# Opening of a hybrid decoder step: squares on VectorE, bias products behind the norm's sums, second group's weights asked for in the opening

**Profile.** The page is one execution under the profiler, slowest core; times in us unless marked ns, Lnnn a source line. Parts: engine busy times, 40 slices in busy tenths (PEclk is TensorE's granted clock), DMA queues, the critical chain, the costliest instruction groups (busy, mean ns, idle before and its releaser), DMA issues. The chain is left out here.

```text
span 1585.2 us, 22875 instructions
## 1 busy us (share of the span) xinstructions
PE 1412.5 (89%) x7770; PEld 1096.9 (69%) x7770; DVE 810.0 (51%) x2000; ACT 528.2 (33%) x969; POOL 107.4 (7%) x147
## 2 busy tenths in 40 slices
PE   6989999999998789899998998998878799999396
PEld 3868777877877578588776775866645476677285
DVE  2138667756856500323574476368264466555412
ACT  4233344254333210102233243333244244544102
POOL 0011121212112000010000000000000000000000
PEclk7989999999999899899998998999768899999698
DMA  6076456465645245134205214210331475654211
GB/s 181 4 213 194 130 190 190 144 198 169 190 132 189 68 139 135 30 91 114 67 1 121 67 41 109 79 40 22 93 94 46 126 197 148 182 155 135 66 53 54
DMA packets 145288, 182.25 MB, mean 115 GB/s; under 512 B 46996, under 2 KB 108876, under 8 KB 144860
## 3 DMA queue, kind: packets, MB, share of 16 engines
q1 hardware_dynamic: 133848, 141.31, 30.8%
q0 software_dynamic: 11344, 39.79, 9.0%
HBM read 158.93 MB, written 26.52 MB: 117 GB/s over the span
## 5 line engine op out<-in xcount | busy, mean ns | idle before, releaser
L275 PE MATMUL psum<-arena 128*128 128x260 f32 x1536 | 351.7, 386 | 6.9 <-DMA arena<-in_ssd_w_in 6.9
L275 PEld LDWEIGHTS psum<-arena 128*128 128x128 f32 x1536 | 289.9, 191 | 55.3 <-DMA arena<-in_ssd_w_in 7.3
L328 PE MATMUL psum<-arena 128*128 128x128 f32 (+10 forms) x1372 | 195.1, 286 | 84.4 <-DVE arena L1958 31.6
L1591 PE MATMUL psum<-arena 128*128 128x260 f32 x1120 | 264.1, 391 | 3.2 <-PEq L191 2.5
L328 PEld LDWEIGHTS psum<-arena 128*128 128x128 f32 (+10 forms) x1372 | 152.8, 146 | 140.2 <-issue 46.6
L1591 PEld LDWEIGHTS psum<-arena 128*128 128x128 f32 x1120 | 210.0, 192 | 49.2 <-issue 12.5
L1077 PE MATMUL psum<-arena 128*128 128x260 f32 x656 | 150.4, 394 | 6.7 <-PEq L600 4.8
L1077 PEld LDWEIGHTS psum<-arena 128*128 128x128 f32 x656 | 128.5, 196 | 28.3 <-issue 7.5
L1831 ACT ACTIVATE arena<-arena 128x128 f32<-128x128 f32 (+3 forms) x128 | 71.9, 562 | 163.0 <-DVE arena L1975 157.9
L1217 PE MATMUL psum<-arena 128*128 128x252 f32 x512 | 119.3, 387 | 1.8 <-ACT arena L1212 1.8
L1882 DVE TENSOR_TENSOR arena<-psum,arena 128x260 f32<-128x260 f32 x100 | 42.8, 428 | 148.5 <-PE psum L1591 139.6
(11 more groups left out here) (272 smaller groups left out, 1626.9 us busy)
## 6 DMA issues: line engine op xcount, KB each, us to landing
arena<-in_cache_kv SPq DMA_DIRECT2D x128, 256.0 KB, 4.3
arena<-in_ssd_w_in SPq DMA_DIRECT2D x16, 1024.0 KB, 5.4
arena<-in_nsa_w_in SPq DMA_DIRECT2D x16, 1024.0 KB, 5.2
arena<-scr_rows POOLq DMA_DIRECT2D x16, 520.0 KB, 6.6
arena<-in_ssd_w_in SPq DMA_DIRECT2D x16, 512.0 KB, 5.3
arena<-scr_rows POOLq DMA_DIRECT2D x8, 1024.0 KB
arena<-in_state_ssm POOLq DMA_DIRECT2D x16, 512.0 KB, 5.8
arena<-scr_bc SPq DMA_DIRECT2D x16, 512.0 KB, 4.3
```

Of the source, the lines that this page charges most:

```text
L275: mm = nc.tensor.matmul(psum[:, b + h, 0:HALF], w[:, k, n % 2 * P:(n % 2 + 1) * P], xn[:, k, h * HALF:(h + 1) * HALF], start=(k == 0), sto ...
L328: return nc.tensor.transpose(out, in_, ident[0:k, 0:k])
L1591: mm = nc.tensor.matmul(half_bank(bank), w[:, k, :], x[:, k, :], start=(k == 0 and m in (0, 1, 3, 4)), stop=(k == 3), skip_group_check=m i ...
```

**Old kernel.**

- median of 3 runs (lowest to highest): 1588.32 us (1585.16 to 1589.49)
- profiled execution, its span: 1586.75 us, 1585.2 us
- busy share over the span: PE, PEld, DVE, ACT, POOL: 89%, 69%, 51%, 33%, 7%
- mean granted TensorE clock, whole span: 0.934
- granted clock, 17 to 32 us and 32 to 41 us: 0.50, 0.84
- granted clock, 41 to 80 us: 1.00
- granted clock, 93 to 99 us and 99 to 102 us: 0.50, 0.87
- granted clock, 102 to 165 us: 1.00
- TensorE waits for the second group's weights: 6.9 us, once

**Reference program.**

```
u = rmsnorm(x, norm_w) @ w_in                # D 1024; z, xbc, dt_raw split from u
z, xbc, dt_raw = split(u)
xbc_act = silu(conv4(xbc) + conv_b)          # xs, bm, cm
dt = softplus(dt_raw + dt_bias)
y, h_last = ssd_scan(xs, dt, -exp(a_log), bm, cm, ssm_prev)   # 8 groups of 4 heads
out = x + (group_norm(y + xs * d_skip) * silu(z)) @ w_out
rmsnorm(x, w) = x * rsqrt(mean(x * x) + 1e-6) * w
rel_bias table (32 x 16): gathered by distance, used by the attention layer later
```

**Patch.**

- VectorE squares each turned piece as soon as ScalarE has copied it out, adds it up in four steps by token range and two over the whole width, and so makes the sums' input; ScalarE's eight squares and VectorE's seven adds go.
- TensorE runs the two ones products as soon as those sums stand, and all six bias products behind them; ScalarE evacuates all six behind Ln and Exp. The first bias product moves from bank 2 to a bank by the rule of the others.
- SyncE asks for the second group's wx and wbc inside the opening block, once the first group's tiles 2 and 4 are full, not in the second block. The second group's wz is asked for as before, at the start of the second block.

```diff
--- before.py
+++ after.py
@@ -353,7 +353,7 @@
 
     def job_bank(j):
 
-        return bank(j) if j <= n_norm else psum[:, j % 4, :] if j < n_bias else psum[:, 6 + j % 2, :]
+        return bank(j) if j < n_norm else psum[:, j % 4, :] if j < n_bias else psum[:, 6 + j % 2, :]
 
     with nc.Block() as block:
         @block.sync
@@ -389,20 +389,20 @@
 
             sp.wait_ge(rows_done, 6)
             sp.dma_start(scr_rows, rows[0:SH]).then_inc(st_scr, 16)
+            sp.wait_ge(tile_full.sem, tile_full.at(0, 2))
+            weights_x(sp, 1)
+            sp.wait_ge(tile_full.sem, tile_full.at(0, 4))
+            weights_bc(sp, 1)
             sp.wait_ge(st_scr, 48)
 
         @block.tensor
         def _(pe):
             pe.wait_ge(ld_const, 16)
-            for j, (emit, _dst, _src, (s, v)) in enumerate(jobs):
+            for j, (emit, _dst, _src, (s, v)) in enumerate(jobs[0:n_norm]):
                 pe.wait_ge(s, v)
-                if s is ld_rel:
-                    pe.wait_ge(rel_mask, 1)
                 if j >= 8:
                     pe.wait_ge(job_out, j - 7)
                 emit(bank(j))[-1].then_inc(job_done, 1)
-                if j == n_norm:
-                    break
 
             def job(j):
                 _emit, (s, v) = jobs[j][0], jobs[j][3]
@@ -411,17 +411,13 @@
                     pe.wait_ge(rel_mask, 1)
                 _emit(job_bank(j))[-1].then_inc(job_done, 1)
 
-            for j in range(n_norm + 1, n_norm + 4):
-                pe.wait_ge(job_out, n_norm + 1)
-                job(j)
-
-            pe.wait_ge(summed, KT - 1)
+            pe.wait_ge(summed, 7)
             for h in range(2):
                 mm = nc.tensor.matmul(psum[:, 6 + h, 0:HALF], ones, sumsq0[:, h * HALF:(h + 1) * HALF],
                                       start=True, stop=True)
             mm.then_inc(ssq_done, 1)
-            for j in range(n_norm + 4, n_bias):
-                pe.wait_ge(job_out, j - 3)
+            for j in range(n_norm, n_bias):
+                pe.wait_ge(job_out, max(n_norm, j - 3))
                 job(j)
 
             pe.wait_ge(ld_dt, 48)
@@ -461,18 +457,15 @@
                 act.wait_ge(job_done, j + 1)
                 nc.scalar.activation(jobs[j][1], jobs[j][2](job_bank(j)), ACT.Copy).then_inc(job_out, 1)
 
-            for j in range(n_norm + 1):
+            for j in range(n_norm):
                 job_evac(j)
-            act.wait_ge(job_out, n_norm)
-            for k in range(KT):
-                nc.scalar.activation(xn[:, k, :], xT[:, k, :], ACT.Square).then_inc(sq_done, 1)
             act.wait_ge(ssq_done, 1)
             act.wait_ge(eps_done, 1)
             nc.scalar.activation(std.rearrange("p (h t) -> p h t", h=2), halves(psum, 6), ACT.Ln, bias=epsc,
                                  scale=1.0 / D).then_inc(var_done, 1)
             act.wait_ge(var_done, 1)
             nc.scalar.activation(rstd, std, ACT.Exp, scale=-0.5).then_inc(std_done, 1)
-            for j in range(n_norm + 1, n_bias):
+            for j in range(n_norm, n_bias):
                 job_evac(j)
 
             s = Steps(act, act_setup)
@@ -502,11 +495,23 @@
         def _(dve):
             nc.vector.memset(rel[32:33, :], NEG).then_inc(rel_mask, 1)
             nc.vector.memset(epsc, EPS).then_inc(eps_done, 1)
-            for k in range(1, KT):
-                dve.wait_ge(sq_done, k + 1)
-                if k > 1:
-                    dve.wait_ge(summed, k - 1)
-                nc.vector.tensor_tensor(sumsq0, xn[:, 0, :] if k == 1 else sumsq0, xn[:, k, :], ALU.add).then_inc(summed, 1)
+
+            for a in range(4):
+                at = slice(a * P, (a + 1) * P)
+                for half in range(2):
+                    ks = slice(half * 4, half * 4 + 4)
+                    dve.wait_ge(job_out, a * 2 + half + 1)
+                    nc.vector.tensor_tensor(xn[:, ks, at], xT[:, ks, at], xT[:, ks, at], ALU.mult).then_inc(sq_done, 1)
+                dve.wait_ge(sq_done, a * 2 + 2)
+                nc.vector.tensor_tensor(xn[:, 0:4, at], xn[:, 0:4, at], xn[:, 4:8, at], ALU.add).then_inc(summed, 1)
+            dve.wait_ge(job_out, 9)
+            nc.vector.tensor_tensor(xn[:, :, SEQ:T], xT[:, :, SEQ:T], xT[:, :, SEQ:T], ALU.mult).then_inc(sq_done, 1)
+            dve.wait_ge(sq_done, 9)
+            nc.vector.tensor_tensor(xn[:, 0:4, SEQ:T], xn[:, 0:4, SEQ:T], xn[:, 4:8, SEQ:T], ALU.add).then_inc(summed, 1)
+            dve.wait_ge(summed, 5)
+            nc.vector.tensor_tensor(xn[:, 0:2, :], xn[:, 0:2, :], xn[:, 2:4, :], ALU.add).then_inc(summed, 1)
+            dve.wait_ge(summed, 6)
+            nc.vector.tensor_tensor(sumsq0, xn[:, 0, :], xn[:, 1, :], ALU.add).then_inc(summed, 1)
             dve.wait_ge(std_done, 1)
             s = Steps(dve, dve_setup)
             s.turn(0)
@@ -609,17 +614,16 @@
                     sp.dma_start(bc_rows[r].rearrange("p b s n -> p (b s n)"),
                                  bass.AP(scr_bc.tensor, g * (NB * 2 * SN) + r * 1024, [[0, P], [1, 1024]])).then_inc(ld_row[r], 16)
 
-            def weights(i):
-                sp.wait_ge(tile_full.sem, tile_full.at(i, 4))
-                weights_bc(sp, i + 1)
+            def weights(i, first=False):
+                if not first:
+                    sp.wait_ge(tile_full.sem, tile_full.at(i, 4))
+                    weights_bc(sp, i + 1)
                 sp.wait_ge(tile_full.sem, tile_full.at(i, 6))
                 sp.sem_inc(carrier, 1)
                 weights_z(sp, i + 1)
                 keep_window(sp, i)
 
-            sp.wait_ge(tile_full.sem, tile_full.at(0, 2))
-            weights_x(sp, 1)
-            weights(0)
+            weights(0, first=True)
             with sp.Fori(1, SG - 1) as i:
                 sp.wait_ge(tile_full.sem, tile_full.at(i, 2))
                 weights_x(sp, i + 1)
```

**Effect.** The edit hardly moved the run time (-0.43%).

The change makes the kernel faster by 0.43%: the ratio to the kernel before is 0.9957, 95% interval [0.9942, 0.9971]. Medians of 18 runs each are 1582.49 us (1576.87 to 1588.36) after and 1589.34 us (1584.47 to 1595.62) before, a difference of 6.9 us. Single runs of one kernel scatter by about 11 us, so single times of two kernels can't be compared. Positions in the opening scatter less: the first group's projection starts at 37.80, 38.27 and 37.87 us in three profiles with this opening, and at 40.79 and 41.31 us in two with the opening of before.

What follows compares the result with a forecast made beforehand. The prediction took TensorE, busy 89% of the span, as the bound, so time saved in its waits should reach the end. Opening 5.7 plus second block 5.5 make 11.2 us: 1588.3 - 11.2 = 1577.1 us, predicted 1577, range 1571.5 to 1582.

Steps and rivals of the forecast that it cites:

- VectorE's squares bring the sums 8.2 us forward: Opening, norm: twelve VectorE operations of about 0.70 us and four others end the sums near 18.1 us, not 26.3 us.
- 4.3 to 6.2 us of this reach the projection, likeliest 5.7: Opening: first group's projection starts at about 34.6 to 36.5 us, not 40.8 us, behind bias and dt instructions on TensorE.
- the latest start: Opening: the upper end given for the start of the first group's projection, 36.5 us.
- the clock might rise on the way: Opening, TensorE: bias products end by 27 us if the clock rises from 0.50, otherwise by 29 us.
- the wait for the weights, 6.9 us, goes and 5.5 us of it are gained: Second block: wait before 93.8 us goes; turning begins at 101.4 us, not 107.4 us; 6.0 us less about 0.5 us.
- 0.5 us for the clock: Second block: about 0.5 us lost if the new 2.5 us TensorE gap lowers the clock for a moment.
- forecast to land in time: Second block: VectorE's product loses its 1.6 us wait for a transfer competing with the weights, ending near 101.3 us.
- what is gained stays: Behind the second block: TensorE, busy from there on, carries the whole 11.2 us to the end.

**Why the direction was right and the size too large.**

**Main cause.** The change gains 6.0 us in the trace (6.9 us between the medians, 0.43%) in two halves of 3.0 us: TensorE reaches the first group's projection at 37.8 us instead of 40.8 us, and loses 3.0 us less between the second block's start and its state products (26.1 us instead of 29.0 us). The forecast was 11.2 us, 5.7 in the opening and 5.5 in the second block, and its 1577 us lay 5.5 us under the measured 1582.5 us, its upper bound of 1582 us just under it too. The gain came out short because what stands next on TensorE set the pace once the waits were gone. In the opening, 8.93 us of bias products and 8.71 us of time-step products stand behind the sums without a stop, at clock 0.50 up to 32 us, so VectorE's 8.1 us could not arrive whole. In the second block, a 3.94 us stop for VectorE's product and a fall of the clock behind it (1.7 us) took the place of the 6.91 us wait. The two shortfalls are 2.7 and 2.5 us. The medians fell 4.3 us short of the forecast gain. The other 1.0 us to the measured 1582.5 us is the starting point: 1588.32 us from three runs, and 1589.34 us from eighteen.

**That VectorE's squares bring the sums 8.2 us forward: right, in part by luck.** Squares and adds of 512 columns take 0.69 us each (0.70 had been assumed). The first turned piece was ready at 7.7 us and not at 7.1 us, and the row of VectorE's operations took 10.5 us and not 11.0 us; the two misses nearly cancel. So the ones products start at 18.27 us instead of 26.4 us, and the scaled tiles are done at 28.55 us instead of 36.66 us, 8.1 us earlier. The Trainium skill, in VectorE: DVE Perf Modes, section "The TRN2 errata", gives 691 ns for an f32 tensor_tensor add over 512 elements; the trace agrees (0.69 us).

**That 4.3 to 6.2 us of this reach the projection, likeliest 5.7: too high; 3.0 us.** The step that failed is the length of TensorE's list behind the sums. The mechanism was seen (bias products now stand between): their end was forecast between 27 and 29 us, and 7.2 to 8.7 us for the time-step products behind them. The likeliest start of the projection, 35.1 us, takes 7.2 us for these and an end of the bias products at 27.9 us. Measured: the bias products end at 29.2 us (8.93 us), and the time-step products take 8.71 us, because the clock is 0.50 up to 32 us. They took 8.74 us before as well, which the trace of before showed. That is 1.2 us on the first term and 1.5 us on the second. The sum was also added up wrong: the two upper ends, 29 and 8.7 us, make 37.7 us, which is what came, and not the 36.5 us that was given as the latest start. TensorE's stops tell the same: ahead of the projection they add up to 8.0 us before (4.59, 0.68, 1.33 and 1.39 us) and to 4.97 us after, 3.0 us less, while the work between them hardly changed (20.3 and 19.7 us of ones, bias and time-step products; the prompt came 0.7 us later in the profile of after). With the bias products cut to 16 columns, which leaves out most of each bias row, the projection started at 32.4 us, so they cost 5.4 us where they stand. But their place is what the gain lives on: with the squares on VectorE and four of the six products ahead of the sums again, the projection started at 41.5 us (about 40.0 us without a late start of these products, an estimate) and the ratio was 0.9996 [0.9977, 1.0016]. Behind the sums they fill TensorE's hole while the root and the scaling are made. Their rows are read by the attention layer only; a place behind the first group's projection, or in the 3.94 us stop of the second block, was not tried.

**That the clock might rise on the way: it didn't, and not for idleness alone.** With the stop ahead of the sums filled by ten 128x260 products that nobody reads, the ones products ran at clock 1.00 in 1.04 us instead of 2.10 us and the bias products took 5.90 us instead of 8.93 us, but the clock fell to 0.50 in the middle of the bias products, with TensorE busy 4.0 of 4.0 us. The projection started 3.0 us earlier than with the change. The Trainium skill, in TensorE: Matmul & The Clock Gate, section "Part 1: The HAM clock gate", says that half rate is the default and that activity releases it; by that rule the clock would be low after the stop and rise with sustained work. The traces agree on the first (0.50 behind a stop of 4.97 us). On the second they agree for the time-step products, during which the clock rose to 1.00 in all eight profiles, and not for the bias products: TensorE worked on them without a break from 20.3 us and the clock was still 0.50 when they ended at 29.2 us.

**That the wait for the weights, 6.9 us, goes and 5.5 us of it are gained: right on the wait, too high on the gain; 3.0 us.** The wait is gone. The forecast saw that TensorE would then wait about 2.5 us for VectorE's product of the first group and took 0.5 us for the clock. Two steps failed here. The first is the overlap of transfers: the rows that VectorE needs from scratch memory, forecast to land in time once the weights were out of the way, still landed 13.6 us behind the block's start (13.8 us before), so TensorE's wait was 3.94 us, 1.3 us more. A copy of the window cache to the output, next in SyncE's queue, had moved up from 102.7 us to 85.3 us; with that copy alone held back the rows came 12.8 us behind the start and the wait was 3.18 us, against 3.62 to 3.94 us in the four profiles with the copy beside them and no filler. So the copy explains 0.4 to 0.8 us of the 1.3 us, and the rest stays open. The second is the price of the clock: it fell to 0.57 from 100 to 104 us, 1.7 us lost where 0.5 us had been put down. With eight 128x260 products that nobody reads in this stop the clock stayed at 1.00 and the 1.7 us came back.

**That what is gained stays: right for this change, but no rule.** The lead of 6.0 us at the state products was 6.1 us at 745 us and 5.5 us at 1135 us. With the bias products cut short it went from 11.4 to 7.7 us by 336 us, and with four of them ahead of the sums from 2.6 us to 4.1 us behind. In the traces the two parts of the change add up, each to about 3 us in its own stretch. The times do not show it: with the weights asked for late again the ratio was 0.9986 [0.9972, 1.0000], with the opening of before 0.9992 [0.9975, 1.0010], and with both parts 0.9957 [0.9942, 0.9971]. The parts make 0.0022, the whole 0.0043, and the intervals are too wide to tell whether these differ.

**What stays open.** With the bias products cut short, a lead of 11.4 us at the state products (0.72% of the time) showed as 0.9945 [0.9927, 0.9963]. TensorE's waits for VectorE's product in the turns of the later groups, from 150 to 345 us, were 3.7 us there, 5.7 us with four bias products ahead of the sums, 1.3 us with the change and 1.2 us before; what makes them vary was not tested. Why the clock falls behind the 24-column turns in the opening in some profiles (1.7 us) and not in others, and why it differs from 1160 to 1190 us, was not tested. Behind 1136 us the profile of before is 3.1 to 4.5 us slower than the seven others, half of this change or more.

**What to carry to other kernels.**

When work is brought forward on one engine, add up the whole list of the engine that ends the stage, from the instant when its input stands, at the clock that the trace shows for that kind of product; the saved wait is only the upper bound. Keep small products for the holes that the chain of other engines leaves, and not ahead of what starts that chain. When a wait for a transfer is removed, look at what the issuing queue will send next in its place and at the next wait behind it; and where a stop can't be removed, 128x260 products that nobody reads, ten in the stop ahead of the sums and eight in the one ahead of the turning, gained more here (0.9919 [0.9899, 0.9939] against 0.9957 [0.9942, 0.9971]): they held the clock at 1.00 through the second stop, and into the bias products behind the first.

**What the runs showed of the hardware.**

- In the kernel with filler, TensorE's clock fell from 1.00 to 0.50 during 5.90 us of products of 33 rows and 16 columns, with no idle time between them. The time-step products, 128 rows by 32 columns, took 8.57 to 9.74 us in all eight profiles, and the clock rose to 1.00 during them.
- In five profiles a stop of 3.18 to 3.94 us ahead of the turning was followed by a fall of the clock; from there to the state products it took 11.15 or 11.16 us each time, and 9.44 to 9.50 us in the three without that fall. A step of 1.10 us over the barrier was followed by none.
- 32 turns of 24x24 with TensorE busy throughout were followed by a fall of the clock in four of the eight profiles; the tile behind them took 8.97 us instead of 7.29 us there.
